# Layer 0's four ZA tiles multiplied as fill inside its attention, and read back from DRAM for silu

## The chip, the cores and the metric

The kernel runs on one core of one Trainium2 chip. The metric is the device time of one execution in microseconds (us). The kernel before was timed three times: 2605.24, 2605.58 and 2607.51 us, median 2605.58 us. One further execution was taken by the profiler: 2605.42 us, of which 2603.6 us are the span of its instructions.

## The reference

Two layers of a backbone over 1024 latent and 256 context tokens with 1024 channels. Each layer mixes one modulated stream in three ways and merges the results:

```
p_lat = _split_proj(u_lat @ w_in[l])            # q, k, v, z_a, s_b, s_c, s_h, z_s, c_a, c_g, z_c, g_m
o_lat = _blocked_attention(q_l, k_all, v_all)    # 8 query heads, 2 key heads of 64
br_a = (o_attn * silu(z_a)) @ w_pa               # attention branch, gated by z_a
br_b = (s_b * dwconv3(s_c * s_h) * silu(z_s)) @ w_ps
hc   = silu(layer_norm(dwconv31(c_a * sigmoid(c_g)) + b))
br_c = (hc * silu(z_c)) @ w_pc + b_pc
merged = sigmoid(g_a)*br_a + sigmoid(g_b)*br_b + sigmoid(g_c)*br_c
h = layer_norm(alpha*h + gate * (merged @ w_o))
```

Layer 0 computes this for all 1280 tokens, layer 1 for the 1024 latent tokens (keys and values for all). Modulation (shift, scale, gate) is silu(c) @ w_mod + b_mod. All is float32.

## The kernel before, in words

All activations lie with the channel on the 128 partitions and the tokens along the free dimension. The combined input projection is cut into 62 column tiles of 128 channels; each tile is a job: 8 slices of the inner dimension, and for each slice three products, because every float32 operand is split into a high and a low part (wh, wl of the weights, Uh, Ul of the stream): wh*Uh, wl*Uh, wh*Ul. A job for layer 0 is 72 matmuls, 48 of 512 columns and 24 of 256, since the 1280 tokens go in chunks of 512, 512 and 256. SyncE (SP) loads a tile's weights into wraw, GpSimd (POOL) splits them into wh and wl, TensorE (PE) multiplies, ScalarE (ACT) and VectorE (DVE) read PSUM. Two tiles are in flight by parity. The order on every engine is written out by hand, and each engine goes through its list strictly in order.

A layer runs in stages: the q, k, v jobs; the attention; the branch phase (jobs ZA, then CONF, SHORT and ZC); the merge (24 tiles); the output projection with its layer norm. `NJ` and the `I_...` numbers place a job in this order.

During the attention PE also multiplies other input tiles as fill. `fill_table` cuts the fill's matmuls into slices: `SLICE_LAT[l][kt]` says how many matmuls of 512 columns stand behind step `kt` of each attention unit, and what is left over follows behind the attention (keys "e"). A finished chunk of fill is copied out of PSUM to stg by ACT (L1383) and stored to the DRAM tensor graw (L1385). In both layers the fill holds the 24 gate tiles; in layer 1 it also holds the four ZA tiles (`N_FILL = [N_G, N_G + 4]`). So in layer 1 the branch phase reads the four ZA tiles back from graw to SBUF (`load_za`, L625), ACT takes the silu there (L1480), and DVE multiplies with the attention's output qo (L1961, signalled by s_yaf); `load_za` waits until the attention's last output is written and all of the fill's chunks are stored. In layer 0 the four ZA tiles are ordinary jobs behind the attention, and ACT takes the silu out of PSUM (L1485). In both, SP then stores the product to yAd (L635).

Two things exist in layer 0 alone. First, the modulation matrices for later use come in by SP in four turns of eight loads of 512 KB into wmB (`load_mod`, L613); the region is that of the attention's probabilities, so the first turn comes behind the attention, two loads with each of the four steps of the loop in which SP also waits for the ZA products and stores them. Second, PE multiplies them in four turns too (`mod_rows`, L958), each of which starts with a wait for all eight loads of its turn; turn 0 stands right behind the first CONF job. In that place POOL also waits for the fourth ZA product before it clears the pads of hc (L828) and splits the third CONF tile.

Of the kernel before, what the change touches and what calls it, by code (L numbers as in the profile page):

```python
# [23 lines left out]
KW = W3 // P  # L24
# [24 lines left out]
W_ORDER += [*_ZC]  # L49
N_WIN = len(W_ORDER)  # L50
N_G = 24
N_FILL = [N_G, N_G + 4]


I_QKV, I_G, I_ZA, I_CONF, I_SHORT, I_ZC, I_M, I_OUT, NJ = 0, 6, 30, 34, 42, 58, 62, 86, 102
# [81 lines left out]
def wide(i):  # L137

    return W3 if I_M <= i < I_OUT else D
# [14 lines left out]
def filled(l):  # L154

    return N_FILL[l] > N_G


def is_gate(n):

    l, i = tile_of(n)
    return i < 0 or I_G <= i < I_G + N_FILL[l]


def jobs_of(n):

    l, i = tile_of(n)
    return l * ((NJ - N_G) // 2) + (i - (N_FILL[l] if i >= I_G + N_FILL[l] else 0)) // 2 + 1


def gate_chunks(l):

    return [(g, c, m) for g in range(N_FILL[l]) for c, m in chunks(TL[l])
            if l == 0 or not N_G - N_PRE <= g < N_G or c >= GRP]
# [18 lines left out]
def att_units(l):  # L193
    u = [(t, g, 0, NTOK) for t in range(LAT // P) for g in range(NKV)]
    if TL[l] > LAT:
        u += [(t, g, LAT // P, CTX // P) for t in range(LAT // P, NTOK) for g in range(NKV)]
    return u
# [78 lines left out]
PT = pt_table()  # L276


SLICE_LAT = {0: (4, 9, 4, 7, 4, 7, 4, 9, 9, 9), 1: (3, 8, 3, 7, 3, 7, 3, 7, 8, 7)}
SLICE_CTX = (12, 22)  # L280


# [47 lines left out]
def build(nc, hT_in, cvec, wmod0, wmod, w8, w4, vecs, gains, rope, ident_in, outT):  # L330
    with ExitStack() as ctx:
# [191 lines left out]
        s_o = sem("o_written")  # L523
        s_zl = [sem(f"z_attn_landed{i}") for i in range(2)]
        s_zs = sem("z_attn_silu")
# [31 lines left out]
        def wait_job(eng, n):  # L557

            eng.wait_ge(mm[n % 2], jobs_of(n))
# [11 lines left out]
        def _(sp):  # L571
            def load(n):
                l, i = tile_of(n)
                w = wide(i)
                if w == W3:
                    src = w4[l, i - I_M]
                elif i < 0:
                    src = w8[l, I_G + N_G + i]
                else:
                    src = w8[l, i if i < I_M else N_WIN + (i - I_OUT) % KD]  # L580
                if n >= 2:
                    sp.wait_ge(wsplit[n % 2], n // 2 * 2)
                sp.dma_start(wraw[n % 2][:, :w], src).then_inc(wland[n % 2], 16)
# [13 lines left out]
            for l in range(DEPTH):  # L597
                j0 = J0[l]
                T = TL[l]
                ahead = 2 if filled(l) else 0  # L600
                for i in range(2, I_CONF + ahead):
                    load(j0 + i)
                    if l > 0 and i == 2:
                        for t, d in enumerate((0, 1, 4, 5)):
                            sp.wait_ge(s_norm, 20 * l)
                            sp.dma_start(e[d][:, :TALL], tabs[t]).then_inc(s_tabl, 16)

                def load_mod(turn, ks):

                    if turn > 0:  # L610
                        sp.wait_ge(s_wmu, KD * turn)
                    for k in ks:
                        sp.dma_start(wmB[k][:], wmod[turn, k]).then_inc(s_wmb, 16)  # L613

                if l == 0:
                    wait_job(sp, I_ZA)
                def load_za(i):

                    if i < 2:
                        sp.wait_ge(s_o, unit_base(l) + len(att_units(l)))
                        for p in range(2):
                            sp.wait_ge(s_gst[p], 8 * (chunk_base(l) - N_PRE * l + len(gate_chunks(l))))
                    sp.dma_start(e[4 + i % 2][:, :T], graw[N_G + i][:, :T]).then_inc(s_zl[i % 2], 16)  # L625

                if filled(l):
                    load_za(0)
                    load_za(1)
                for i in range(KW):  # L630
                    load(j0 + I_CONF + ahead + i)
                    if l == 0:
                        load_mod(0, range(2 * i, 2 * i + 2))
                    sp.wait_ge(s_yaf, KW * l + i + 1)
                    sp.dma_start(yAd[i][:, :T], e[2 + i % 2][:, :T]).then_inc(s_yast[i % 2], 16)  # L635
                    if filled(l) and i + 2 < KW:
                        load_za(i + 2)
                if l + 1 < DEPTH:
                    for p in range(2):
                        sp.wait_ge(s_yast[p], 8 * KW * (l + 1))  # L640
                    sp.wait_ge(s_tab, 4)
                    sp.dma_start(cosT[1][:], rope[0]).then_inc(s_rope, 16)
                    sp.dma_start(sinT[1][:], rope[1]).then_inc(s_rope, 16)
                    sp.dma_start(gain[:], gains[l + 1]).then_inc(s_gain, 16)
                for i in range(I_CONF + KW + ahead, I_M):
                    if l == 0 and i in (I_CONF + 4, I_CONF + 6, I_CONF + 8):
                        load_mod((i - I_CONF) // 2 - 1, range(KD))
                    load(j0 + i)

                def load_gate(q):  # L650
                    if q < 2:
                        sp.wait_ge(s_yb, KW * (l + 1))
                    else:
                        sp.wait_ge(s_gp, N_G * l + q - 1)
                    sp.dma_start(e[2 + q % 2][:, :T], graw[q][:, :T]).then_inc(s_gl[q % 2], 16)

                def load_ya(i):
                    if i < 2:
                        sp.wait_ge(s_lacc, 20 * l + KW)
                        for p in range(2):  # L660
                            sp.wait_ge(s_yast[p], 8 * KW * (l + 1))
                    else:
                        sp.wait_ge(s_ya, KW * l + i - 1)
                    sp.dma_start(e[i % 2][:, :T], yAd[i][:, :T]).then_inc(s_yal[i % 2], 16)

                for q in range(N_G):
                    load(j0 + I_M + q)
                    if q == 1:
                        load_gate(0)
                        load_gate(1)  # L670
                    elif q > 1:
                        load_gate(q)
                    if q == 3:
                        load_ya(0)
                        load_ya(1)
                    if q in (5, 6):
                        load_ya(q - 3)

                src = hT_in if l == 0 else hT1
                if l > 0:  # L680
                    sp.wait_ge(s_hst, 16 * 2 * KD)
                for g in range(2):
                    c0, w = group(l, g)
                    for j in range(KD):
                        for n in ([0, 1] if g == j == 0 else [g * KD + j + 1]):
                            if n < 2 * KD and not is_kept(j0 + I_OUT + n):
                                load(j0 + I_OUT + n)
                        if j >= 2:
                            sp.wait_ge(s_z, KD * (2 * l + g) + j - 1)
                        elif g == 0:  # L690
                            sp.wait_ge(s_gp, N_G * (l + 1) - 1 + j)
                        sp.dma_start(e[2 + j % 2][:, c0:c0 + w], src[j][:, c0:c0 + w]).then_inc(s_hin[j], 16)
                if l + 1 < DEPTH:
                    for n in range(j0 + NJ, J0[l + 1] + 2):
                        load(n)
# [607 lines left out]
        def _(act):  # L1303
# [26 lines left out]
            for l in range(DEPTH):  # L1330
                j0 = J0[l]
# [144 lines left out]

                for i in range(KW):
                    if filled(l):
                        act.wait_ge(s_zl[i % 2], 16 * (i // 2 + 1))
                        fn(e[4 + i % 2][:, :T], e[4 + i % 2][:, :T], ACT.Silu).then_inc(s_zs, 1)  # L1480
                        continue
                    wait_job(act, j0 + I_ZA + i)
                    if i >= 2:
                        act.wait_ge(s_yaf, KW * l + i - 1)
                    fn(e[4 + i % 2][:, :T], slot(i % 2, T), ACT.Silu).then_inc(sfree[i % 2], 1)  # L1485
# [243 lines left out]
        def _(dve):  # L1729
# [67 lines left out]
            for l in range(DEPTH):  # L1797
                j0 = J0[l]
# [155 lines left out]
                for i in range(KW):  # L1954
                    if i >= 2:
                        dve.wait_ge(s_yast[i % 2], 16 * (2 * l + 1))
                    if filled(l):
                        dve.wait_ge(s_zs, i + 1)
                    else:
                        wait_slot(dve, j0 + I_ZA + i)  # L1960
                    tt(e[2 + i % 2][:, :T].rearrange("p (t c) -> p t c", c=P), qo[:, :T // P, i * P:(i + 1) * P],  # L1961
                       e[4 + i % 2][:, :T].rearrange("p (t c) -> p t c", c=P), ALU.mult).then_inc(s_yaf, 1)
# [328 lines left out]
```

## Time and profile before

| what | value |
|---|---|
| median of three runs | 2605.58 us |
| profiled execution | 2605.42 us (span 2603.6 us) |
| PE busy | 2571.3 us, 99% of the span |
| DVE, POOL, ACT busy | 67%, 39%, 33% |
| layer 0: attention with fill | about 116 to 683 us |
| layer 0: ZA jobs and first CONF job | about 683.6 to 752.7 us |
| layer 0: rest of the branch phase | to about 1131 us |
| layer 1: attention with fill ends | about 2047 us |

Times in the rows are us from the span's start. "idle before" is the engine's idle time ahead of a group or an instruction, with what ended it. Matmuls are pipelined, so one matmul's duration is longer than the distance from it to the next.

### The profile page before, as it was taken

What the parts mean: (1) busy time and instruction counts of PE and PEld (TensorE: products, weight loads), DVE (VectorE), ACT (ScalarE), POOL (GpSimd) and SP (SyncE); (2) the same over time, 40 slices, a digit from 0 to 9 for tenths busy, and PEclk for the clock granted to TensorE, in tenths of its full rate; (3) what the DMA queues carried; (4) which work ended last, traced back from release to release, by engine and by line L of the source; (5) the groups of instructions that cost most, each with busy time, mean ns of one, the idle gap of its engine ahead of it and who ended that gap; (6) DMA issues with size and microseconds to landing.
All of it is one profiled execution on the core that took longest, in us unless ns stands there. A gap on an engine that the chain in (4) does not pass through costs nothing.

```text
span 2603.6 us, 32703 instructions
## 1 busy us (share of the span) xinstructions
PE 2571.3 (99%) x13292; PEld 2159.9 (83%) x13292; DVE 1742.7 (67%) x1849; ACT 848.7 (33%) x1280; POOL 1023.5 (39%) x883
## 2 busy tenths in 40 slices
PE   9999999999999999999999999999999999999997
PEld 7888888888887888888878788888888788887886
DVE  3856666665129988846657865666676399885756
ACT  3334444444100000035324433454554200006324
POOL 3721211112334334334575773221232355554670
PEclk9999999999999999999999999999999999999999
DMA  7111111111265111124343512111121311114432
GB/s 287 41 57 49 43 49 43 49 43 54 81 218 192 33 41 41 33 92 151 128 152 126 177 58 77 41 53 41 45 73 57 113 62 49 49 55 136 145 126 89
DMA packets 77477, 224.70 MB, mean 86 GB/s; under 512 B 8720, under 2 KB 14096, under 8 KB 76304
## 3 DMA queue, kind: packets, MB, share of 16 engines
q1 hardware_dynamic: 55584, 184.05, 20.8%
q10 hardware_dynamic: 21744, 38.56, 3.9%
q8 instruction: 106, 1.74, 0.3%
q14 instruction: 43, 0.35, 0.0%
HBM read 175.39 MB, written 47.19 MB: 85 GB/s over the span
## 4 chain that ended last, share of the span: by engine, by line
PE 92%; DVE 3%; issue 1%; POOL 1%; ACT 1%; DMA 1%; ACTq 0%; DVEq 0%; SPq 0%; POOLq 0%
PE PS L854 49%; PE PS L1063 24%; PE PS L1128 6%; PE PS L1104 6%; PE PS L1115 6%; DVE e L2037 1%; POOL wl L719 1%; PE PS L958 1%; PE PS L943 1%; PE PS L937 0%; DVE Z L2157 0%; POOL wh L717 0%; DMA vec<-vecs 0%; PE PS L1091 0%; DVE Z L2131 0%
## 5 line engine op out<-in xcount | busy, mean ns | idle before, releaser
L717 POOL CAST wh<-wraw 128x512 fp32r<-128x512 f32 (+1 forms) x394 | 333.2, 846 | 938.5 <-PE PS L854 544.2
L719 POOL TENSOR_TENSOR wl<-wraw,wh 128x512 fp32r<-128x512 f32 (+1 forms) x394 | 567.9, 1441 | 31.6
L854 PE MATMUL PS<-Uh,wh 128*128 128x512 f32 (+1 forms) x1472 | 545.2, 371 | 3.1 <-POOL wl L719 1.3
L854 PE MATMUL PS<-Uh,wl 128*128 128x512 f32 (+1 forms) x1472 | 538.8, 367 | 0.0
L854 PE MATMUL PS<-Ul,wh 128*128 128x512 f32 (+1 forms) x1472 | 533.2, 367 | 0.0
L1972 DVE SCALAR_TENSOR_TENSOR cv<-hc,vec,cv 128x1024 f32<-128x1024 f32 x360 | 438.6, 1245 | 8.7
L1063 PE MATMUL PS<-Uh,wh 128*128 128x512 f32 (+1 forms) x1024 | 386.5, 377 | 5.2 <-ACT stgP L1644 4.2
L1063 PE MATMUL PS<-Uh,wl 128*128 128x512 f32 (+1 forms) x1024 | 383.4, 374 | 0.0
L1063 PE MATMUL PS<-Ul,wh 128*128 128x512 f32 (+1 forms) x1024 | 383.0, 374 | 0.0
L1940 DVE TENSOR_TENSOR PTl<-PS,PTh 128x512 fp32r<-128x512 f32 x328 | 225.9, 690 | 190.9 <-ACT PTh L1456 188.1
L854 PEld LDWEIGHTS PS<-Uh,wh 128*128 128x128 f32 x1472 | 277.6, 189 | 53.7 <-issue 8.7
L854 PEld LDWEIGHTS PS<-Ul,wh 128*128 128x128 f32 x1472 | 276.3, 188 | 46.8 <-issue 1.2
L854 PEld LDWEIGHTS PS<-Uh,wl 128*128 128x128 f32 x1472 | 277.7, 189 | 45.0 <-issue 1.0
L1893 DVE TENSOR_REDUCE nm<-PS 128x1 f32<-128x1280 f32 (+1 forms) x144 | 196.6, 1370 | 140.3 <-PE PS L1104 139.7
L1456 ACT ACTIVATE PTh<-PS 128x512 fp32r<-128x512 f32 x328 | 192.0, 597 | 286.2 <-PE PS L1115 284.7
L793 POOL CAST qT<-qT 64x1024 fp32r<-64x1024 f32 x36 | 37.2, 1035 | 486.6 <-DVE qT L1884 486.6
L1063 PEld LDWEIGHTS PS<-Uh,wh 128*128 128x128 f32 x1024 | 193.3, 189 | 36.4 <-issue 4.0
L1063 PEld LDWEIGHTS PS<-Ul,wh 128*128 128x128 f32 x1024 | 193.2, 189 | 30.7
L1063 PEld LDWEIGHTS PS<-Uh,wl 128*128 128x128 f32 x1024 | 193.4, 189 | 28.9
L1424 ACT ACTIVATE Pr<-PS,nm 128x1280 f32<-128x1280 f32 (+1 forms) x144 | 177.1, 1232 | 13.8 <-DVE nm L1893 13.6
L1104 PEld LDWEIGHTS PS<-kT,qT 128*128 128x128 f32 x800 | 147.6, 188 | 30.2 <-issue 0.9
L1104 PE MATMUL PS<-kT,qT 128*128 128x512 f32 (+1 forms) x800 | 172.3, 351 | 0.1
(175 smaller groups left out, 3749.5 us busy)
## 6 DMA issues: line engine op xcount, KB each, us to landing
wraw<-w SPq DMA_DIRECT2D x156, 512.0 KB, 3.5
graw<-stg ACTq DMA_DIRECT2D x96, 256.0 KB, 2.0
wmB<-wmod SPq DMA_DIRECT2D x32, 512.0 KB, 6.7
e<-graw SPq DMA_DIRECT2D x24, 640.0 KB, 3.9
e<-graw SPq DMA_DIRECT2D x28, 512.0 KB, 3.7
wraw<-w SPq DMA_DIRECT2D x48, 256.0 KB, 4.1
wmA<-wmod SPq DMA_DIRECT2D x8, 1024.0 KB, 18.0
hL<-hT_in SPq DMA_DIRECT2D x8, 640.0 KB, 20.7
```

What stands on the lines that cost most here:

```text
L717: nc.gpsimd.tensor_copy(hi[:, s], wraw[par][:, s]).then_inc(whi[par], 1)
L719: nc.gpsimd.tensor_tensor(lo[:, s], wraw[par][:, s], hi[:, s].bitcast(F32), ALU.subtract).then_inc(wsplit[par], 1)
L854: ins = mmul(PS[:, at + c:at + c + m], w[:, k * P:(k + 1) * P], x[:, k, c0 + c:c0 + c + m], start=(first and a == 0), stop=(last and a == 2))
L1063: ins = mmul(PS[:, FB[x % 2]:FB[x % 2] + m], w[n % 2][:, k * P:(k + 1) * P], u[:, k, c:c + m], start=(r == 0), stop=(r == 23))
L1104: ins = mmul(PS[:, s0 + c:s0 + c + m], qT[un % 2][:, a, h * P:(h + 1) * P], kT[:, g, k0 * P + c:k0 * P + c + m], start=(a == 0), stop=(a = ...
L1115: ins = nc.tensor.transpose(PS[:, PT0[bank] + h * P:PT0[bank] + (h + 1) * P], Pr[:, un % 2, h, kt * P:(kt + 1) * P], ident[:])
L1128: ins = mmul(PS[:, O0:O0 + 512], Vt[:, k0 + kt, g, :], x[b][:], start=(kt == 0 and a == 0), stop=(kt == nk - 1 and a == 1))
L1424: fn(Pr[:, g, h, :nk * P], PS[:, s0:s0 + nk * P], ACT.Exp, bias=nm[:, m:m + 1], accum_out=rs[:, g, h:h + 1]).then_inc(s_exp, 1)
L1456: fn(PTh[(sb + step) % 3][:], PS[:, PT0[bank]:PT0[bank] + 512], ACT.Copy).then_inc(pt_hi[bank], 1)
L1893: nc.vector.reduce_max(nm[:, m:m + 1], PS[:, s0:s0 + nk * P], AX_X, negate=True).then_inc(s_nm, 1)
L1940: tt(PTl[b][:], PS[:, PT0[bank]:PT0[bank] + 512], PTh[b][:].bitcast(F32), ALU.subtract).then_inc(pt_free[bank], 1)
L1972: ins = stt(cv[:, i, c0:c0 + n], hc[:, i, CPAD * who + c0 + tap:CPAD * who + c0 + tap + n], vec[:, l, wt:wt + 1], cv[:, i, c0:c0 + n], ALU ...
```

## The change

Layer 0's fill now holds 28 tiles as layer 1's does, with larger slices in `SLICE_LAT[0]`. The four ZA jobs behind layer 0's attention are gone; their products come back from graw through `load_za`. SP's wait for the first ZA job, which kept the wmB loads behind the attention, becomes a wait for the attention's last output. The first pair of loads of CONF weights moves ahead of this loop, as in layer 1.

```
-N_FILL = [N_G, N_G + 4]
+N_FILL = [N_G + 4, N_G + 4]
-    return l * ((NJ - N_G) // 2) + (i - (N_FILL[l] if i >= I_G + N_FILL[l] else 0)) // 2 + 1
+    return sum((NJ - N_FILL[a]) // 2 for a in range(l)) + (i - (N_FILL[l] if i >= I_G + N_FILL[l] else 0)) // 2 + 1
-SLICE_LAT = {0: (4, 9, 4, 7, 4, 7, 4, 9, 9, 9), 1: (3, 8, 3, 7, 3, 7, 3, 7, 8, 7)}
+SLICE_LAT = {0: (5, 11, 5, 9, 5, 9, 5, 10, 11, 10), 1: (3, 8, 3, 7, 3, 7, 3, 7, 8, 7)}
...
                 if l == 0:
-                    wait_job(sp, I_ZA)
+                    sp.wait_ge(s_o, len(att_units(l)))
...
                 for i in range(KW):
-                    load(j0 + I_CONF + ahead + i)
+                    if ahead + i < KW or l > 0:
+                        load(j0 + I_CONF + ahead + i)
                     if l == 0:
                         load_mod(0, range(2 * i, 2 * i + 2))
                     sp.wait_ge(s_yaf, KW * l + i + 1)
                     sp.dma_start(yAd[i][:, :T], e[2 + i % 2][:, :T]).then_inc(s_yast[i % 2], 16)
                     if filled(l) and i + 2 < KW:
                         load_za(i + 2)
...
-                for i in range(I_CONF + KW + ahead, I_M):
+                for i in range(I_CONF + KW + (ahead if l > 0 else 0), I_M):
...
-                        act.wait_ge(s_zl[i % 2], 16 * (i // 2 + 1))
+                        act.wait_ge(s_zl[i % 2], 16 * (KW // 2 * l + i // 2 + 1))
...
-                        dve.wait_ge(s_zs, i + 1)
+                        dve.wait_ge(s_zs, KW * l + i + 1)
```

SP's queue behind layer 0's attention, before (a row is line, operation, destination and source, what it waits for; wraw is a weight tile, wmB a modulation block, y_attn_float counts the ZA products):

```order
L583 DMA wraw0_135<-w8 128x1024 [waits w_split0,mm_done0]
L613 DMA wmB0_96<-wmod 128x1024
L613 DMA wmB1_97<-wmod 128x1024
L635 DMA yAd<-e2_117 128x1280 [waits y_attn_float]
L583 DMA wraw1_136<-w8 128x1024 [waits w_split1]
L613 DMA wmB2_98<-wmod 128x1024
L613 DMA wmB3_99<-wmod 128x1024
L635 DMA yAd<-e3_118 128x1280 [waits y_attn_float]
L583 DMA wraw0_135<-w8 128x1024 [waits w_split0]
L613 DMA wmB4_100<-wmod 128x1024
L613 DMA wmB5_101<-wmod 128x1024
L635 DMA yAd<-e2_117 128x1280 [waits y_attn_float]
```

The same place in the changed kernel, from the first read of graw on:

```order
L625 DMA e4_119<-graw 128x1280 [waits gate_chunk_stored0,gate_chunk_stored1,o_written]
L625 DMA e5_120<-graw 128x1280 [waits gate_chunk_stored1,gate_chunk_stored0,o_written]
L583 DMA wraw0_135<-w8 128x1024 [waits w_split0]
L613 DMA wmB0_96<-wmod 128x1024
L613 DMA wmB1_97<-wmod 128x1024
L636 DMA yAd<-e2_117 128x1280 [waits y_attn_float]
L625 DMA e4_119<-graw 128x1280
L583 DMA wraw1_136<-w8 128x1024 [waits w_split1]
L613 DMA wmB2_98<-wmod 128x1024
L613 DMA wmB3_99<-wmod 128x1024
L636 DMA yAd<-e3_118 128x1280 [waits y_attn_float]
L625 DMA e5_120<-graw 128x1280
```

Four reads of graw now stand in this queue, two of them ahead of the first wmB load, and the first waits for the whole fill's stores. The last two wmB loads (wmB6, wmB7) stand behind the third store to yAd in both kernels.

ACT at the end of layer 0's attention, before (stg is the copy of a fill chunk, e the ZA tile):

```order
L1383 ACTIVATE stg1_123<-PS 128x256 [waits gate_chunk_stored1,gate_chunk_done]
L1385 DMA graw<-stg1_123 128x256 [waits gate_chunk_read]
L1485 ACT_TABLE_LOAD
L1485 ACTIVATE e4_119<-PS 128x1280 [waits mm_done0]
L1485 ACTIVATE e5_120<-PS 128x1280 [waits mm_done1]
L1485 ACTIVATE e4_119<-PS 128x1280 [waits y_attn_float,mm_done0]
L1485 ACTIVATE e5_120<-PS 128x1280 [waits y_attn_float,mm_done1]
```

And in the changed kernel:

```order
L1384 ACTIVATE stg1_123<-PS 128x256 [waits gate_chunk_stored1,gate_chunk_done]
L1386 DMA graw<-stg1_123 128x256 [waits gate_chunk_read]
L1481 ACT_TABLE_LOAD
L1481 ACTIVATE e4_119<-e4_119 128x1280 [waits z_attn_landed0]
L1481 ACTIVATE e5_120<-e5_120 128x1280 [waits z_attn_landed1]
L1481 ACTIVATE e4_119<-e4_119 128x1280 [waits z_attn_landed0]
L1481 ACTIVATE e5_120<-e5_120 128x1280 [waits z_attn_landed1]
```

The silu waits for a DMA where it waited for a job on PE. PE's list holds 11116 rows in both kernels.

## Rows read from the trace of the kernel before

**Rows 1.** The page: busy us (share of the span) and count of each engine.
```profile
PE 2571.3 (99%) x13292; PEld 2159.9 (83%) x13292; DVE 1742.7 (67%) x1849; ACT 848.7 (33%) x1280; POOL 1023.5 (39%) x883
```

**Rows 2.** Chain of waits, longest pieces: start us, us, what; 110 to 760 us.
```profile
116.20 14.71 PE PS L1063 x76
...
683.10 0.52 issue
683.62 69.13 PE PS L854 x360
752.75 3.57 PE PS L958 x32
```

**Rows 3.** Busy time by stretch, layer 0: us; busy (count) by engine; PEclk, DMA share, GB/s.
```profile
175.00:683.60 508.60, 508.05 (x2890) 439.11 (x2889) 306.48 (x468) 229.43 (x433) 100.28 (x99) 1.00 0.14 48
683.60:752.30 68.70, 68.68 (x358) 59.22 (x359) 8.42 (x4) 6.25 (x5) 23.68 (x23) 1.00 0.43 139
```

**Rows 4.** Groups of matmuls by form: fill (L1063) and jobs (L854); busy us, mean ns.
```profile
L854 PE MATMUL PS<-Uh,wl 128*128 128x512 f32 x1152 | 449.1, 390 | 0.0
L1063 PE MATMUL PS<-Uh,wl 128*128 128x512 f32 x832 | 328.7, 395 | 0.0
L854 PE MATMUL PS<-Uh,wl 128*128 128x256 f32 x320 | 90.5, 283 | 0.0
L1063 PE MATMUL PS<-Uh,wl 128*128 128x256 f32 x192 | 54.7, 285 | 0.0
```

**Rows 5.** Order of time, layer 0 behind the attention: start us, us, engine, line.
```profile
703.41 0.91 SPq L613 DMA_DIRECT2D wmB<-wmod  x2
...
744.68 0.91 SPq L613 DMA_DIRECT2D wmB<-wmod  x2
...
753.50 0.33 SPq L642 DMA_DIRECT2D cosT<-rope  x1
...
756.38 4.39 SPq L613 DMA_DIRECT2D wmB<-wmod  x8
```

**Rows 6.** Order of time, layer 1 behind its attention.
```profile
2046.91 0.60 ACT L1383 ACTIVATE stg<-PS 128x512 f32<-128x512 f32 x1 [4.84 <-PE PS L1063]
...
2049.65 1.68 SPq L625 DMA_DIRECT2D e<-graw  x2
...
2053.92 1.06 ACT L1480 ACTIVATE e<-e 128x1024 f32<-128x1024 f32 x1 [4.75 <-DMA e<-graw]
...
2068.70 0.15 POOL L828 MEMSET hc<- 128x60 f32 x1 [17.78 <-DVE e L1961]
...
2070.97 0.47 PE L854 MATMUL PS<-Uh,wh 128*128 128x512 f32 x1 [1.32 <-POOL wl L719]
```

**Rows 7.** DMA issues: count, KB each, us to landing; 683 to 760 us, then the page.
```profile
wmB<-wmod SPq DMA_DIRECT2D x15, 512.0 KB, 6.6
wraw<-w SPq DMA_DIRECT2D x5, 512.0 KB, 3.6
yAd<-e SPq DMA_DIRECT2D x4, 640.0 KB, 7.8
...
e<-graw SPq DMA_DIRECT2D x24, 640.0 KB, 3.9
```

**Rows 8.** Busy time by stretch, columns as in rows 3: DMA throughput.
```profile
704.00:712.00 8.00, 8.00 (x49) 7.09 (x48) 0.00 (x0) 0.55 (x1) 0.45 (x1) 1.00 0.85 280
756.00:773.00 17.00, 17.00 (x91) 14.39 (x88) 3.11 (x5) 0.00 (x0) 6.16 (x5) 1.00 1.00 384
2049.70:2050.90 1.20, 1.20 (x7) 0.96 (x6) 0.00 (x0) 0.00 (x0) 1.20 (x1) 1.00 0.34 51
```

**Rows 9.** PE in order of time at the start; then a stretch at the end.
```profile
0.99 4.64 PE L983 MATMUL PS<-ones 128*128 128x128 f32 x20 [0.99 <-POOL eps L748]
...
12.60 3.15 PE L983 MATMUL PS<-ones 128*128 128x128 f32 x26
...
2595.00:2604.00 9.00, 0.00 (x0) 0.00 (x0) 4.53 (x9) 5.05 (x11) 0.00 (x0) 0.50 0.53 175
```

## Prediction

> **What bounds the kernel now.** I read the page first, then the chain of waits, then the stretches around layer 0's attention, and last the same place in layer 1, which already works as layer 0 shall. The page shows PE busy 99% of the span, with every other engine at 67% or less [rows 1]. The question is whether a busy PE is a PE at its pace here. The chain of waits answers it: the five jobs behind layer 0's attention, 360 matmuls, take 69.13 us, 13.83 us a job of 72; in the fill 76 matmuls, a tile and four more, take 14.71 us [rows 2], and four matmuls of the larger form are at most a fifteenth of it. So a tile costs the same as fill and as a job. The groups by form say the same: 395 against 390 ns for 512 columns, 285 against 283 ns for 256 [rows 4]. In the attention with its fill PE is idle 0.55 of 508.6 us, behind it 0.02 of 68.7 us [rows 3]. There is no hole in the attention for more fill to drop into, and none behind it to close, apart from 0.52 us where PE goes over from fill to jobs [rows 2].
>
> **The change, part by part.** Call A the end of the last fill matmul (683.10 us in the kernel before).
>
> *PE's work.* Four ZA jobs leave the place behind A: 4 x 13.83 = 55.3 us less. The same 288 matmuls come into the attention: at the pace just read, 55.3 us more. Net 0. The forms' means (5 ns in 395 for 192 matmuls) put it at up to 1 us more; a transition or two less is 0.5 us gained. I take 0, with -1 and +2 as ends: the copies out of PSUM (12 chunks more) and the POOL splits lie beside at least 13.8 us of PE work a tile, as they do for the 24 tiles now.
>
> *The ZA reads, silu and products.* Layer 1 shows them: last copy of a fill chunk at 2046.91, SP issues the reads at 2049.65, silu starts at 2053.92, POOL gets the fourth product at 2068.70, and PE lost 1.32 us waiting for POOL's split [rows 6]. By itself this would cost layer 0 little, as a job is 13.83 us there. But two more things hang on it in layer 0.
>
> *The wmB loads.* `mod_rows(0)` stands right behind the first CONF job and waits for all eight loads. Before, four ZA jobs lay in between: the first pair of loads was issued at 703.41, the last at 744.68 [rows 5], and `mod_rows` began at 752.75, 69.65 us behind A [rows 2]. Now PE is there at 0.52 + 13.83 = 14.35 us behind A. The loads have not moved to match. They still start behind the attention, because the region is that of the probabilities; on SP's queue two reads of graw now stand ahead of them, and the other two, two weight tiles and three stores to yAd stand between them. What SP moves up to the last wmB load is:
>
> - 4 reads of graw and 3 stores, 640 KB each [rows 7]: 7 x 0.655 = 4.59 MB
> - 2 weight tiles and 8 wmB, 512 KB each [rows 7]: 10 x 0.524 = 5.24 MB
> - together 9.83 MB.
>
> When does it start? In layer 1 the reads were issued 2.74 us behind the start of the last copy [rows 6]; the last chunk in layer 0 is half as wide, so about 2.5 us behind A. In the 1.2 us behind the issue little moved, 51 GB/s [rows 8]. So data flows from about A + 3.7.
>
> How fast? With four transfers queued (a weight tile, two wmB, one store) 280 GB/s; with eleven or more queued 384 GB/s [rows 8]. Here five to nine are queued most of the time: SP waits for a ZA product three times before the last pair, but two or more pairs' worth of transfers is then still underway. I take 325, between the two. 9.83 MB take 30.2 us (35.1 at 280, 25.6 at 384), so the last wmB lands at A + 33.9 (38.8, 29.3). PE waits 33.9 - 14.35 = 19.6 us (24.4, 15.0). Behind the waiting PE instruction stands the whole branch phase; DVE, ACT and POOL have only the ZA products to do until the next CONF job is done. PE is at its pace from there to the end, so nothing gives it back.
>
> The DMA page of the Trainium skill ("DMA: Bandwidth & Descriptors", section "Where 436 GB/s comes from") puts what HBM gives one core at about 358 GB/s. The row with 384 GB/s is above that, so the measurement decides and I keep it as the fast end. By the page's figure, as an estimate, the wait would be 16.8 us and the time about 2624.
>
> *The clock behind the wait.* At the end of the trace, with PE idle, the granted clock is 0.50, the lower of the two levels (1.2 GHz). At the start 20 small matmuls take 4.64 us, 0.232 us each, and later 26 take 3.15 us, 0.121 each [rows 9]: the first cost 20 x 0.111 = 2.2 us more. No row shows a fall inside the program, since PE is never idle that long there. I take one such start, 2.2 us. Ends: 0, and 5.8 if `mod_rows` (3.57 us [rows 2]) runs wholly at the lower level and the start comes behind it.
>
> The Trainium skill ("TensorE: Matmul & The Clock Gate", section "HAM oscillation — how this bites in real kernels") says that a wait for DMA long enough lets the clock fall, and that the next matmuls start cold. The rows at both ends of the program agree; whether it holds in the middle no row here shows. By the rule the sum is as below, without it 2.2 us less.
>
> *What hangs on SP behind this.* The rope and gain loads and wmB's second turn were issued 0.8 and 3.6 us behind the start of `mod_rows(0)` [rows 2, 5]. Now the first must wait for the fourth store to yAd, 0.655 MB behind the last wmB, so about 3 us later. They and the second turn are 6.3 MB with a weight tile, 16.4 us at 384 GB/s [rows 8], and PE needs them two jobs and `mod_rows` later (3.57 + 27.7 = 31.2 us). That cover holds, by some 8 us at 384 and 2 us at 280. POOL's split of the third CONF tile, the wait of layer 1, falls into PE's wait.
>
> *Sum.* The profiled execution, 2605.42 us (the median of the runs is 2605.58), + 0 + 19.6 + 2.2 = 2627.2. I say 2627 us, about 0.8% slower. Its own range runs from 2605.4 - 1 + 15.0 + 0 = 2619.4 to 2605.4 + 2 + 24.4 + 5.8 = 2637.6.
>
> **Rivals.**
>
> *The loads come in time.* PE then waits only for POOL's split as in layer 1, 1.32 us [rows 6]: 2607 us, which is no change. For it: the wait in layer 1 was that small, and 14.35 us of PE work cover it. Against: 9.83 MB in 14.35 - 3.7 = 10.7 us is 920 GB/s, and 384 is the most that a stretch shows [rows 8]. Or the change doesn't do what its queue order says. Chance 4%.
>
> *Fill is cheaper than jobs: the other side.* If PE's busy time in the attention hides slack between scores, transposes and fill, some of the 55.3 us vanish there. It needs 21.8 of 55.3 us, 39%, hidden to break even; with all of it the time would be 2605.4 + 21.8 - 55.3 = 2572. For it: matmuls' ends are modelled, so busy is no proof. Against: a tile as fill and a tile as a job take the same time from the chain [rows 2], and both forms the same mean [rows 4]. Chance 3%.
>
> *The second turn is late too.* If the queue runs at 280 GB/s, the wait is 24.4 us, and rope, gain and wmB's second turn use up their cover; another 5 us of wait and a second slow start of 2.2 would give 2605.4 + 24.4 + 2.2 + 7.2 = 2639. For it: 280 GB/s is what was measured in exactly this mix [rows 8]. Against: with eleven queued it was 384. Chance 8%.
>
> **How the numbers follow.** The forecast has 85%, the rivals 4, 3 and 8%. 0.2% is 5.2 us, about what a measurement of this kernel can tell from no change. Slower: forecast and third rival, 93%; the same 4%; faster 3%. For the range I take 2616 to 2636: it covers the forecast with most of its ends and a little beneath (a queue faster than any stretch shows), and leaves the second and third rival out and the first.
>
> **What would show it.** Right: behind layer 0's attention one job, then PE idle 15 to 24 us at `mod_rows`, put down to the DMA of wmB; all eight wmB landed some 34 us behind A, with DMA at 280 to 384 GB/s from A + 3.7; a granted clock of 0.50 in that place; the attention some 55 us longer and still without idle time; every stage behind it as long as before. Wrong: wmB landed by A + 15, or an attention that grows by much less than 55 us, or a wait of PE in the attention for POOL's splits or ACT's copies, which I cost at nothing.

## The result, and the profile after

The changed kernel takes 2623.43 us (median of six runs, 2621.72 to 2625.51), the kernel before beside it 2607.63 us: ratio 1.0063, 95% interval 1.0051 to 1.0076. By the ratio that is 16.4 us slower (13.3 to 19.8; the two medians differ by 15.8), where 21.8 us were forecast. The profiled execution took 2621.72 us, its span is 2619.9 us, 16.3 us above the span before.

The page's first part, then the chain of waits behind layer 0's attention (start us, us, what). Lines of the changed kernel stand one lower than before, so L855 is the jobs' line, L1064 the fill's and L959 that of `mod_rows`.

```profile
PE 2572.5 (98%) x13292; PEld 2160.7 (82%) x13292; DVE 1735.3 (66%) x1849; ACT 854.8 (33%) x1292; POOL 1019.5 (39%) x883
```

```profile
738.01 0.02 issue
...
740.25 3.95 DMA e<-graw
...
747.49 6.40 DMA e<-graw
...
757.17 0.44 SPq L613
757.61 0.04 issue
757.65 10.88 DMA wmB<-wmod
768.53 0.04 issue
768.58 5.59 PE PS L959 x32
774.17 13.99 PE PS L855 x72
...
802.37 3.57 PE PS L959 x32
```

PE has as many matmuls as before and 1.2 us more of busy time [rows 1]; what grew is idle time. The fill ends at 738.01 where it ended at 683.10 [rows 2], 54.91 us later. From there the chain leaves PE: two reads of graw, the products on them, then a wmB load, and only then `mod_rows`. PE's own list in order of time, with the idle time ahead of an instruction in brackets, says how long that was:

```profile
738.52 0.47 PE L855 MATMUL PS<-Uh,wh 128*128 128x512 f32 x1 [0.52 <-issue]
...
768.58 5.59 PE L959 MATMUL PS<-wmB,csilu 128*32 128x512 f32 x32 [16.05 <-DMA wmB<-wmod]
```

One job runs, then PE stands still for 16.05 us. SP's list shows the four pairs of wmB loads, which were 13.7 to 13.8 us apart before and are now issued as SP gets past its waits:

```profile
740.25 0.81 SPq L625 DMA_DIRECT2D e<-graw  x2
...
741.58 1.34 SPq L613 DMA_DIRECT2D wmB<-wmod  x2
...
749.03 1.55 SPq L613 DMA_DIRECT2D wmB<-wmod  x2
...
752.06 1.14 SPq L613 DMA_DIRECT2D wmB<-wmod  x2
...
757.17 0.94 SPq L613 DMA_DIRECT2D wmB<-wmod  x2
```

Busy time by stretch (columns as in rows 3), the attention first and then the place of the wait:

```profile
175.00:737.90 562.90, 562.86 (x3180) 486.89 (x3178) 302.02 (x469) 235.63 (x445) 114.59 (x114) 1.00 0.15 51
738.00:756.00 18.00, 14.01 (x72) 11.95 (x72) 3.70 (x3) 5.49 (x5) 3.75 (x4) 0.99 0.84 299
755.60:772.50 16.90, 3.92 (x20) 0.99 (x24) 2.67 (x2) 3.79 (x3) 3.94 (x7) 0.50 0.83 325
```

The attention with four tiles more has PE idle for 0.04 of 562.9 us, as little as before [rows 3]. In the wait the granted clock is 0.50, the lower level of 1.2 GHz, and it is still there when PE comes back: `mod_rows` takes 5.59 us instead of 3.57 [rows 2].

So the sum reads, on the profiled executions: attention and jobs -0.2 us (54.91 later, and 14.01 of job instead of 69.13), wait +16.05, slow start +2.02, together +17.9 at the end of `mod_rows` (774.17 against 756.32). Up to the end of layer 0 nothing changes that distance. Layer 1 gives 1.6 us back: 0.7 at the third CONF job, which waits for POOL's split 0.59 us in this execution where it waited 1.32 [rows 6], and the rest at later short waits, mostly one of 0.5 us for DVE that is gone:

```profile
2087.93 0.47 PE L855 MATMUL PS<-Uh,wh 128*128 128x512 f32 x1 [0.59 <-POOL wl L720]
```

### The profile page after: what moved, and what is told of

Its sections match the earlier page's. It is cut to its first block, busy times and chain, and to the rows that moved or that the text cites. A ratio compares the mean times of both kernels' runs of the same rounds, so it can differ in the third digit from the quotient of the medians.

```text
span 2619.9 us, 32750 instructions
## 1 busy us (share of the span) xinstructions
PE 2572.5 (98%) x13292; PEld 2160.7 (82%) x13292; DVE 1735.3 (66%) x1849; ACT 854.8 (33%) x1292; POOL 1019.5 (39%) x883
## 4 chain that ended last, share of the span: by engine, by line
PE 91%; DVE 3%; DMA 2%; issue 1%; POOL 1%; ACT 1%; ACTq 0%; SPq 0%; DVEq 0%; POOLq 0%
PE PS L855 46%; PE PS L1064 25%; PE PS L1129 6%; PE PS L1105 6%; PE PS L1116 5%; DVE e L2038 1%; POOL wl L720 1%; PE PS L959 1%; DMA e<-graw 1%; PE PS L944 0%; PE PS L938 0%; DVE Z L2158 0%; DMA wmB<-wmod 0%; POOL wh L718 0%; DMA vec<-vecs 0%
## 5 line engine op out<-in xcount | busy, mean ns | idle before, releaser
L855 PE MATMUL PS<-Uh,wh 128*128 128x512 f32 (+1 forms) x1376 | 511.5, 372 | 2.3 <-issue 1.3
L855 PE MATMUL PS<-Uh,wl 128*128 128x512 f32 (+1 forms) x1376 | 505.1, 368 | 0.0
L855 PE MATMUL PS<-Ul,wh 128*128 128x512 f32 (+1 forms) x1376 | 499.7, 368 | 0.0
L1064 PE MATMUL PS<-Uh,wh 128*128 128x512 f32 (+1 forms) x1120 | 418.8, 374 | 5.2 <-ACT stgP L1645 4.3
L1064 PE MATMUL PS<-Uh,wl 128*128 128x512 f32 (+1 forms) x1120 | 418.6, 374 | 0.0
L1064 PE MATMUL PS<-Ul,wh 128*128 128x512 f32 (+1 forms) x1120 | 418.2, 373 | 0.0
L855 PEld LDWEIGHTS PS<-Uh,wh 128*128 128x128 f32 x1376 | 259.6, 189 | 49.9 <-issue 7.9
L855 PEld LDWEIGHTS PS<-Uh,wl 128*128 128x128 f32 x1376 | 259.7, 189 | 42.8 <-issue 1.0
L855 PEld LDWEIGHTS PS<-Ul,wh 128*128 128x128 f32 x1376 | 258.3, 189 | 44.1 <-issue 1.2
L1064 PEld LDWEIGHTS PS<-Uh,wh 128*128 128x128 f32 x1120 | 211.6, 189 | 39.1 <-issue 3.9
L1064 PEld LDWEIGHTS PS<-Ul,wh 128*128 128x128 f32 x1120 | 211.5, 189 | 32.2
L1064 PEld LDWEIGHTS PS<-Uh,wl 128*128 128x128 f32 x1120 | 211.6, 189 | 31.6
L1425 ACT ACTIVATE Pr<-PS,nm 128x1280 f32<-128x1280 f32 (+1 forms) x144 | 177.2, 1232 | 13.8 <-DVE nm L1894 13.6
L1105 PEld LDWEIGHTS PS<-kT,qT 128*128 128x128 f32 x800 | 148.0, 188 | 30.5 <-issue 0.8
## 6 DMA issues: line engine op xcount, KB each, us to landing
wmA<-wmod SPq DMA_DIRECT2D x8, 1024.0 KB, 17.9
```

What stands on the lines that cost most here:

```text
L855: ins = mmul(PS[:, at + c:at + c + m], w[:, k * P:(k + 1) * P], x[:, k, c0 + c:c0 + c + m], start=(first and a == 0), stop=(last and a == 2))
L1064: ins = mmul(PS[:, FB[x % 2]:FB[x % 2] + m], w[n % 2][:, k * P:(k + 1) * P], u[:, k, c:c + m], start=(r == 0), stop=(r == 23))
L1105: ins = mmul(PS[:, s0 + c:s0 + c + m], qT[un % 2][:, a, h * P:(h + 1) * P], kT[:, g, k0 * P + c:k0 * P + c + m], start=(a == 0), stop=(a = ...
L1425: fn(Pr[:, g, h, :nk * P], PS[:, s0:s0 + nk * P], ACT.Exp, bias=nm[:, m:m + 1], accum_out=rs[:, g, h:h + 1]).then_inc(s_exp, 1)
```

## The experiments

My theory was that PE waits because the wmB loads are queued behind and between the ZA reads and stores, and that the fill itself costs and saves nothing. The rivals: the chain of the ZA products and not the loads holds PE up; fill in the attention has a price of its own; the slow start is not the clock's. Each ratio below is to the kernel before, timed beside it.

**All wmB loads ahead of the ZA reads (e1).** The region of the loads is free once the attention's last output is written, about 15 us before the fill ends.

```
                 if l == 0:
                     sp.wait_ge(s_o, len(att_units(l)))
+                    load_mod(0, range(KD))
...
-                    if l == 0:
-                        load_mod(0, range(2 * i, 2 * i + 2))
```

> The changed kernel with all eight wmB loads of turn 0 issued as soon as the attention's last output is written, ahead of the first read of graw. Theory (PE waits 16.05 us at mod_rows(0) because the wmB loads are queued behind and between the ZA reads and stores, and then pays 2.0 us for the lower clock): the 4.19 MB move under the some 16 us of fill that stand behind the attention's last step, the wait and the slow start are gone, PE idle 0 us there; time as the kernel before, ratio 0.999 to 1.001, some 16 to 18 us under the changed kernel. Rival (the ZA reads, silu, products and POOL's split are what PE ends up waiting for, wmB only shows up as the last to come): a wait of 5 us or more stays at mod_rows(0) or at the third CONF job, ratio 1.002 or more. Rival (fill in the attention costs more than the jobs did): ratio 1.002 or more with no wait to be seen.

Measured: 2606.25 us, ratio 1.0002 (0.9993 to 1.0011). SP's list, then the chain at the same place:

```profile
723.02 3.79 SPq L613 DMA_DIRECT2D wmB<-wmod  x8
...
740.29 0.81 SPq L626 DMA_DIRECT2D e<-graw  x2
```

```profile
738.04 0.52 issue
738.56 14.00 PE PS L854 x72
752.56 3.57 PE PS L958 x32
756.13 14.02 PE PS L854 x72
```

The loads are issued 15 us ahead of the fill's end, the chain does not leave PE, and `mod_rows` is back at 3.57 us. The 16 us were the position of eight loads in one queue. No wait for the ZA products came in its place, and the fill has no price that this measurement can tell and brings no gain.

**All eight together behind the first two reads (e2), and four ahead with one per step (e6).** These two change how many bytes stand ahead of the last wmB load.

```
 # e2
-                    if l == 0:
-                        load_mod(0, range(2 * i, 2 * i + 2))
+                    if l == 0 and i == 0:
+                        load_mod(0, range(KD))
 # e6
                     sp.wait_ge(s_o, len(att_units(l)))
+                    load_mod(0, range(4))
...
-                        load_mod(0, range(2 * i, 2 * i + 2))
+                        load_mod(0, range(4 + i, 5 + i))
```

> The changed kernel with all eight wmB loads issued together behind the first two reads of graw and one weight tile, no longer in pairs behind waits for ZA products. Theory (bytes ahead of the last wmB set the wait): 2 reads of 640 KB, 1 tile and 8 wmB of 512 KB are 6.03 MB; at the 363 to 420 GB/s of the changed kernel they land 14.4 to 16.6 us behind the start of the flow, 17.8 to 20 us behind the last fill matmul, and PE waits 3.5 to 5.7 us instead of 16; the clock falls little or not at all; time 11 to 14 us under the changed kernel, ratio 1.001 to 1.002. Rival (the order matters little, all transfers of this place share one rate and PE needs them all): wait still above 12 us, ratio near 1.006.

> The changed kernel with four of the eight wmB loads of turn 0 issued ahead of the first read of graw and one with each step of the loop. Theory (bytes behind the fill's end and ahead of the last wmB set the wait): 9.83 - 2.10 = 7.73 MB at 363 GB/s are 21.3 us, so the last wmB lands some 24.7 us behind the last fill matmul and PE waits 10 us (8 to 11), between 0 with eight ahead and 16 with none; with a slow start of 2.0 to 2.5 us the time is 12 us above e1, ratio 1.004 to 1.005. Rival (what counts is the chain of the third ZA product, read, silu, product, which releases the last load, and not the bytes): the wait stays above 13 us.

Measured: e2 2614.16 us, ratio 1.0032 (1.0020 to 1.0044); e6 2618.18 us, ratio 1.0048 (1.0034 to 1.0062). PE's idle time at `mod_rows`, e2 and then e6:

```profile
758.70 6.03 PE L959 MATMUL PS<-wmB,csilu 128*32 128x512 f32 x32 [5.90 <-DMA wmB<-wmod]
```

```profile
766.61 4.96 PE L960 MATMUL PS<-wmB,csilu 128*32 128x512 f32 x32 [11.09 <-DMA wmB<-wmod]
```

The bytes ahead of the last load and the wait go together: 9.83 MB and 16.05 us in the changed kernel, 7.73 MB and 11.09 us in e6, 6.03 MB and 5.90 us in e2. Between the first and the last that is 10.15 us for 3.80 MB, 374 GB/s. From the start of the flow to the last landing, busy time by stretch shows the DMA engines busy 99% of the time in the changed kernel and 96% in e6 (the last three columns are the granted clock, the DMA's busy share and GB/s):

```profile
741.70:768.55 26.85, 10.83 (x60) 9.26 (x58) 5.97 (x4) 7.61 (x6) 3.82 (x8) 0.76 0.99 383
744.70:766.60 21.90, 10.83 (x60) 9.26 (x58) 5.97 (x4) 7.61 (x6) 1.40 (x6) 0.83 0.96 357
```

So it is in the main the bytes in the queue. The ZA product that releases the last load is a limit close behind them, and no experiment takes the bytes apart from it: e2 has fewer bytes and also no wait of SP ahead of the loads. The third store to yAd in e1, and behind it the last load in e6:

```profile
756.37 5.03 SPq L635 DMA_DIRECT2D yAd<-e  x2
```

```profile
759.20 0.45 SPq L613 DMA_DIRECT2D wmB<-wmod  x1
```

Even in e1, with no wmB load in its way, that store is issued only 18.3 us behind the fill's end; in e6 the last load is issued 18.2 us behind it, 3.7 us after PE has stopped. So a load that stands behind this store would hardly be issued sooner with fewer bytes of wmB in the queue.

e2's wait lies just above what I expected (3.5 to 5.7 us), and its gain over the changed kernel, 9.3 us, below (11 to 14). Where it missed is the clock: I expected little or no fall in so short a wait. Two stretches of e2, the wait and the first part of `mod_rows`:

```profile
753.00:758.70 5.70, 0.00 (x0) 0.00 (x1) 0.00 (x0) 0.00 (x0) 0.00 (x0) 0.83 0.98 352
758.70:763.50 4.80, 4.80 (x24) 1.18 (x28) 0.29 (x1) 1.27 (x1) 0.00 (x0) 0.50 1.02 422
```

The clock fell before the wait ended, and `mod_rows` takes 6.03 us, 2.46 above its pace: the short wait paid no less for the clock than the long one. At the end of `mod_rows` e2's profile is 8.41 us behind that of the kernel before (764.73 against 756.32), and 5.90 + 2.46 are nearly all of it. e6 paid 1.39 us, less than the 2.0 to 2.5 that I expected.

**PE busy during the wait (e3, and once more as e8).**

```
-            def keep_busy(count):
+            def keep_busy(count, at=1024):
                 for _ in range(count):
-                    mmul(PS[:, 1024:1024 + P], ones[:], ones[:], start=True, stop=True)
+                    mmul(PS[:, at:at + P], ones[:], ones[:], start=True, stop=True)
...
                         if half == 0:
+                            if turn == 0:
+                                keep_busy(70, 2816)
                             mod_rows(turn)
```

> The changed kernel with 70 matmuls of ones into an unused stretch of PSUM (about 15.5 us) ahead of PE's wait for wmB, so that PE works in most of the wait. Theory: wmB lands when it did, so the wait ends at the same place, but the granted clock stays at 1.00 and mod_rows takes 3.57 us instead of 5.59; time 2.0 us under the changed kernel, ratio near 1.0055. Rival (mod_rows is slow for another reason, the traffic into SBUF or wmB arriving piecemeal): mod_rows stays above 5 us with the clock at 1.00 and the time stays.

> The changed kernel once more, for a time and a profile on the same chip as the next. Theory: PE waits 16 us (15 to 17) at mod_rows(0) and mod_rows takes 5.4 to 6 us; ratio 1.005 to 1.0075.

> The kernel of e3 once more (70 matmuls of ones in PE's wait). Theory (the slow start is the clock's): mod_rows takes 3.6 us, the stages up to the end of layer 1's merge come 1.5 to 2.3 us earlier than in e7, and the time is 1 to 2.5 us under e7. Rival (something at the program's end gives it back each time, as in e3's profile, where the clock fell once more in the tail): the time is that of e7 or above, with the lower clock level again in the last 25 us before PE's last matmul.

(e7 is the changed kernel, e8 the kernel of e3, beside each other on one chip.) Measured: e3 2624.95 us, ratio 1.0073 (1.0059 to 1.0087); e7 2622.78 us, 1.0064 (1.0050 to 1.0078); e8 2626.18 us, 1.0074 (1.0062 to 1.0087). `mod_rows` in e7 and in e3, then the stretch around it in e3:

```profile
768.90 5.20 PE L959 MATMUL PS<-wmB,csilu 128*32 128x512 f32 x32 [15.96 <-DMA wmB<-wmod]
```

```profile
768.80 3.64 PE L959 MATMUL PS<-wmB,csilu 128*32 128x512 f32 x32 [0.58 <-DMA wmB<-wmod]
```

```profile
753.00:773.00 20.00, 19.42 (x172) 16.50 (x171) 3.48 (x3) 5.06 (x4) 3.95 (x7) 1.00 0.88 325
```

In that place it did what the theory says: the loads land when they did, the clock stays at 1.00, `mod_rows` is at its pace (3.64 us on this list, 5.59 in the changed kernel and 5.20 in e7, a little under the 5.4 us that I gave as its lower end). The rival, that the traffic slows `mod_rows`, is out. But the whole did not get faster, where 2.0 us (e3) and 1 to 2.5 us (e8) were expected: the times of e3 and e8 lie above e7's, inside each other's intervals. The rival that I gave for e8, a clock that falls again ahead of PE's last matmul, is not it: e8's clock is 1.00 in 2584 to 2609 us (in e3 it was 0.72 in 2600 to 2606). Behind `mod_rows` e8 is 1.33 us ahead of e7, 0.45 of which it already had at the end of the fill. Layer 1 takes it away: 0.8 us go at its merge, where PE waits longer for POOL's split, and 1.2 in its output projection. The waits of PE there, longest first, of e7 and of e8:

```profile
PE PS L855 <- issue: 0.2, 1, 0.2
```

```profile
PE PS L855 <- issue: 1.3, 1, 1.3
```

"Issue" is a wait for nothing that the profile shows; e3 has it too, with 1.4 us. e8's timed runs spread over 5 us and are not explained by its profile. What the extra matmuls (140 instructions in the trace, two for each of the 70) do to the rest of the program stays open.

**Where the fill stands (e4).**

```
-SLICE_LAT = {0: (5, 11, 5, 9, 5, 9, 5, 10, 11, 10), 1: (3, 8, 3, 7, 3, 7, 3, 7, 8, 7)}
+SLICE_LAT = {0: (4, 9, 4, 7, 4, 7, 4, 9, 9, 9), 1: (3, 8, 3, 7, 3, 7, 3, 7, 8, 7)}
```

> The changed kernel with the smaller fill slices of the kernel before: the four ZA tiles are still fill, but some 55 us of fill then stand behind the attention's last step instead of within it. Theory (PE has no slack in the attention, so it does not matter where the fill stands; the ZA reads wait for the last chunk's store in either case): the wait at mod_rows(0) stays within 2 us of 16.05 and the time within 3 us of the changed kernel, ratio 1.005 to 1.007. Rival (the larger slices cost or save time inside the attention): the time moves by more than 4 us against the changed kernel.

Measured: 2624.24 us, ratio 1.0070 (1.0057 to 1.0084), and the same wait:

```profile
771.97 5.75 PE L959 MATMUL PS<-wmB,csilu 128*32 128x512 f32 x32 [16.17 <-DMA wmB<-wmod]
```

Fill in the attention or behind it is the same to PE; the larger slices of the change are worth nothing by themselves. That all of this comes some 3 us later than in the changed kernel has to do with the start of this execution (last section).

**POOL's split ahead of its wait (e5, again as e10), and alone in the kernel before (e9).** The one short wait in layer 1 that rows 6 show was the next to take. The edit is shown against e1; e9 makes it in layer 1 alone.

```
+                split(j0 + I_CONF + 2)
                 pool.wait_ge(s_yaf, KW * (l + 1))
...
                 for n in range(I_CONF + 2, I_CONF + 6):
-                    split(j0 + n)
+                    if n > I_CONF + 2:
+                        split(j0 + n)
```

> The kernel of e1 (all wmB loads ahead of the ZA reads), and POOL's split of the third CONF tile moved ahead of its wait for the fourth ZA product, in both layers. Theory (PE is at its pace everywhere but in single waits, and in layer 1 the third CONF job waits 0.5 to 1.3 us for that split): that wait is gone, time 0.5 to 1.5 us under e1 and as the kernel before or up to 1.5 us under it, ratio 0.9990 to 1.0003. Rival (POOL's order is worth more, since its splits were late in other jobs too): ratio under 0.998.

> The kernel before (ZA jobs behind layer 0's attention), with POOL's split of the third CONF tile moved ahead of its wait for the fourth ZA product in layer 1 alone. Theory (all that e5 gains over the kernel before is layer 1's 1.3 us wait for that split; where layer 0's ZA tiles are multiplied is worth nothing): PE's wait there is gone, time as e5's within 1 us, ratio 0.9990 to 1.0000. Rival (the ZA tiles as fill gain something once the wmB loads are early): e9 is 1 us or more above e5.

> The kernel of e5 once more, beside e9 on the same chip. Theory: ratio 0.9985 to 1.0000, the same as e9 within 0.0005. Rival: under e9 by 0.0005 or more.

Measured: e5 2604.18 us, ratio 0.9992 (0.9983 to 1.0001); e10 2604.32 us, 0.9994 (0.9985 to 1.0003); e9 2605.79 us, 0.9995 (0.9986 to 1.0004). What PE waits for behind layer 1's attention, kernel before and e5:

```profile
PE PS L854 <- POOL wl L719: 1.3, 1, 1.3
PE PS L854 <- issue: 0.7, 1, 0.7
```

```profile
PE PS L856 <- issue: 0.7, 1, 0.7
```

The wait is gone, in e9 as in e5. The ratios lie a little under 1 and their intervals hold it: no version is shown to beat the kernel before. On the rival that the ZA tiles as fill gain something once the loads are early, the signs that I had set disagree: by the medians e9 is 1.6 us above e5 and 1.5 above e10, more than the 1 us named, while the ratios of e9 and e10, timed beside each other, differ by 0.0001. Such a gain is neither shown nor ruled out.

## Why the prediction was right

- *PE at its pace, tile as fill as dear as tile as job.* Right: forecast 0 (-1 to +2), measured -0.2 us, and e4 and e1 show it from two sides. That puts out the rival of cheaper fill.
- *A wait at `mod_rows(0)` for wmB takes the place of the ZA jobs.* Right in place and cause; e1 takes it away whole, e2 and e6 in part. That puts out the rival of loads in time: the last landed 30.5 us behind A, where PE was there after 14.5.
- *Its size* is the term that was mis-sized: 19.6 us forecast, 16.05 measured. The start of the flow (A + 3.7) was right, the end was not: A + 30.5 instead of A + 33.9. The 9.83 MB went at 367 GB/s, not 325. I took a value between the 280 of a burst of four transfers and the 384 of a longer queue [rows 8]. The rate was not one number: it was 320 in the stretch that holds SP's wait for the third ZA product, and in the 11 us ahead of the last landing it was above either end:

```profile
749.00:757.00 8.00, 3.53 (x27) 3.21 (x26) 1.49 (x1) 1.27 (x1) 0.00 (x0) 0.91 0.97 320
757.00:768.00 11.00, 0.00 (x0) 0.00 (x0) 1.49 (x1) 3.79 (x3) 2.93 (x7) 0.50 1.02 421
```

- *The clock.* 2.2 us forecast from the program's start, 2.02 measured. The rule of the Trainium skill ("TensorE: Matmul & The Clock Gate", section "HAM oscillation — how this bites in real kernels"), which no row of before showed in the middle of the program, holds here: granted clock 0.50 behind the wait, and 1.00 where e3 kept PE busy. So the mechanism was right; that the number fits so well is in part luck. The other executions with a wait paid 1.39 (e6), 1.63 (e7), 2.18 (e4) and 2.46 us (e2). And the row of the start does not show the lower clock: in the kernel before the granted clock reads 1.00 over those first 5 us, so what made the 20 matmuls slow there is not shown:

```profile
0.00:5.00 5.00, 4.01 (x19) 4.01 (x20) 0.00 (x0) 1.28 (x1) 0.74 (x8) 1.00 0.62 208
```

- *The second turn and POOL's split stay covered.* Right; `mod_rows(1)` (802.37 in the chain above, 3.57 us) and the third CONF job of layer 0 wait for nothing. That puts out the third rival.
- *Nothing is given back.* Wrong by 1.6 us: small waits of PE for POOL and DVE in layer 1 were shorter in this execution. So the forecast's surplus over the profiles, 21.8 against 16.3 us, is 3.5 of the wait, 1.6 given back, and 0.2 each of the clock and of PE's work.

## What to carry to other kernels

Before moving work off a place, list what had its transfers hidden under it: four jobs took 55 of some 70 us of cover with them, and the loads that lived under it stayed where they were in a queue that also got longer. A transfer behind a wait in an in-order queue should stand where its buffer comes free, not where the loop happens to be; here that alone was 16 us plus the clock. And where the bound engine is at its pace on both sides of a move, as PE was here, the move itself had little to gain: e1, without the wait, is level with the kernel before.

## What the runs showed of the hardware

With enough queued, this core's DMA moved 422 GB/s in and out of SBUF (e2's second stretch above), and the same at the program's start, in both rows below. That is above the 384 GB/s of rows 8 and above the 358 GB/s that the Trainium skill ("DMA: Bandwidth & Descriptors", section "Where 436 GB/s comes from") puts for HBM, as half of what two cores share, and close under the ceiling of 435 GB/s that it gives for SBUF. Here one core ran.

The clock can be at its lower level while PE is busy. The same stretch at the start, in e4 and in the changed kernel:

```profile
8.40:18.40 10.00, 9.55 (x52) 8.28 (x53) 3.77 (x8) 3.35 (x4) 5.82 (x6) 0.50 1.03 424
```

```profile
8.40:18.40 10.00, 8.56 (x71) 7.31 (x72) 4.86 (x8) 4.28 (x4) 6.30 (x6) 1.00 1.03 424
```

In e4's execution the clock stands at 0.50 for these 10 us with PE busy for 9.55 of them, and 52 matmuls run in place of 71. That is where its 3 us come from; e6's execution shows the same. All kernels do the same work up to there, so it differs between executions; what decides it no run here shows. PE's idle time just ahead does not: in e7 it was 1.63 and 1.17 us, in e4 1.30 and 1.16, and e7 kept 1.00.
